# Tail of a decoder-layer kernel: two row sets added by GpSimd for tiles 4 to 8 and by TensorE for tiles 0 to 3, spare blocks that fetch their own rows, and an early square-root table

## The diff under test

Five tiles of the tail (4 to 8) are no longer added by TensorE: GpSimd adds `other` into `rows1` in SBUF with one `tensor_tensor` each, and ScalarE and VectorE read the sum from SBUF. TensorE adds tiles 0 to 3 only, each in its own PSUM banks. The spare blocks' rows: the first two spare blocks still have theirs fetched by the regular turns; the unconditional fetch for a third and fourth, and the fetch for blocks two turns ahead after each spare block, are gone, and a later spare block fetches its own rows inside its branch. ScalarE computes one unused square root of `eps` ahead of the tail. The semaphore `held` is renamed `pool_wrote` and also counts GpSimd's five additions (the renamed lines are left out).

```diff
--- before.py
+++ after.py
@@ -469,6 +469,7 @@
         acc_rows = [y_rows[r0:r0 + NTOK, :] for r0 in ACC]
         other = at(12256, NT, D)
         rows1 = at(30784, NT, D)
+        BY_POOL = 4
         wtab = y_dram.rearrange("b p d -> (b p d) ()")[0:NTOK * 8, :]
         assert NTOK * 8 <= ACC0 * D
 
...
@@ -1663,17 +1664,12 @@
                 return ins
 
             pe.wait_ge(*OTHER_IN[0])
-            for t in range(4):
+            for t in range(BY_POOL):
                 if t == 2:
                     pe.wait_ge(sem("y_ev"), blocks + 2)
                     pe.wait_ge(sem("y_ev2"), blocks + 2)
                 sum_of(t, other, False)
-            for t in range(NT):
-                if t == 4:
-                    pe.wait_ge(*OTHER_IN[4])
-                if t >= 4:
-                    pe.wait_ge(sem("centred"), t - 3)
-                    sum_of(t, other, False)
+            for t in range(BY_POOL):
                 if t in Y_IN:
                     pe.wait_ge(*Y_IN[t])
                 E.do(sum_of(t, rows1, True), sem("summed"))
@@ -2074,13 +2070,18 @@
                             with act.If(i * 2 + 1 < blocks):
                                 spare(i, 1)
 
+            E.step(fn(st4[:, 0, 4:5], eps[:, :], ACT.Sqrt))
             for t in range(NT):
                 n = rows_of(t)
                 s, w = st4[0:n, t % 4, :], other[0:n, t, :]
-                act.wait_ge(sem("summed"), t + 1)
-                if t >= 4:
+                if t < BY_POOL:
+                    act.wait_ge(sem("summed"), t + 1)
+                    z = PS[0:n, 2 * t:2 * t + 2, :]
+                else:
+                    act.wait_ge(sem("pool_wrote"), 4 + t - BY_POOL + 1)
                     act.wait_ge(sem("fin_done"), t - 3)
-                E.step(fn(w.rearrange("p (a b) -> p a b", a=2), PS[0:n, 2 * (t % 4):2 * (t % 4) + 2, :], ACT.Identity, scale=-1.0 / D, accum_out=s[:, 0:1]), sem("totalled"))
+                    z = rows1[0:n, t, :].rearrange("p (a b) -> p a b", a=2)
+                E.step(fn(w.rearrange("p (a b) -> p a b", a=2), z, ACT.Identity, scale=-1.0 / D, accum_out=s[:, 0:1]), sem("totalled"))
                 E.step(fn(w, w, ACT.Square, bias=s[:, 0:1], scale=-float(D), accum_out=s[:, 1:2]))
                 E.do(fn(s[:, 2:3], s[:, 1:2], ACT.Sqrt, bias=eps[0:n, :], scale=1.0 / D), sem("std_done"))
 
@@ -2735,7 +2736,7 @@
                 dve.wait_ge(sem("sl_done"), 2 * i + s + 1)
                 tt(hh_[:, s, :], PS[:, 2 + s, DE:2 * DE], hsl[:, s, :], ALU.mult).then_inc(sem(f"gu_free{s}"), 1)
 
-            def dve_down(i, s, first=False):
+            def dve_down(i, s, first=False, ahead=True):
                 dve.wait_ge(sem("y_mm"), 2 * i + s + 3)
                 if not first:
                     dve.wait_ge(sem(f"yd{s}"), 16 * i)
@@ -2743,7 +2744,8 @@
                 V.tensor_copy(dsts[:, s:s + 1], tokall[:, bass.ds(i * 2 + s, 1)]).then_inc(sem(f"ix{s}"), 1)
                 V.tensor_copy(widx[:, s:s + 1], slotall[:, bass.ds(i * 2 + s + 2, 1)]).then_inc(sem(f"ix{s}"), 1)
                 ts(ysb[:, s, 0:512], PS[:, 4 + 2 * s, :], wrow[:, s:s + 1], None, ALU.mult).then_inc(sem("y_ev2"), 1)
-                rows_T(i + 1, s)
+                if ahead:
+                    rows_T(i + 1, s)
 
             def dve_turn(i, first):
                 for s in range(2):
@@ -2751,9 +2753,11 @@
                 for s in range(2):
                     dve_down(i, s, first)
 
-            def spare(i, s):
+            def spare(i, s, fetched):
+                if not fetched:
+                    rows_T(i, s)
                 dve_up(i, s)
-                dve_down(i, s)
+                dve_down(i, s, ahead=False)
 
             rows_T(0, 0)
             shared_add(NT - 1)
@@ -2764,19 +2768,24 @@
             dve_turn(0, True)
             with dve.Fori(1, NE // 2) as i:
                 dve_turn(i, False)
-            for lo, hi in SPARE:
+            with dve.If(blocks > NE):
+                spare(NE // 2, 0, True)
+                with dve.If(blocks > NE + 1):
+                    spare(NE // 2, 1, True)
+            for lo, hi in ((NE // 2 + 1, SPARE[0][1]),) + SPARE[1:]:
                 with dve.If(blocks > 2 * lo):
                     with dve.Fori(lo, hi) as i:
                         with dve.If(i * 2 < blocks):
-                            spare(i, 0)
+                            spare(i, 0, False)
                             with dve.If(i * 2 + 1 < blocks):
-                                spare(i, 1)
+                                spare(i, 1, False)
 
             for t in range(NT):
                 n = rows_of(t)
                 s, y = st4[0:n, t % 4, :], rows1[0:n, t, :]
                 dve.wait_ge(sem("totalled"), t + 1)
-                E.do(stt(y, PS[0:n, 2 * (t % 4):2 * (t % 4) + 2, :].rearrange("p a b -> p (a b)"), s[:, 0:1], lnw[0:n, 2, :], ALU.add, ALU.mult), sem("centred"))
+                z = PS[0:n, 2 * t:2 * t + 2, :].rearrange("p a b -> p (a b)") if t < BY_POOL else y
+                E.do(stt(y, z, s[:, 0:1], lnw[0:n, 2, :], ALU.add, ALU.mult))
                 dve.wait_ge(sem("std_done"), NT + t + 1)
                 E.step(V.reciprocal(s[:, 3:4], s[:, 2:3]))
                 E.do(stt(y, y, s[:, 3:4], lnw[0:n, 3, :], ALU.mult, ALU.add), sem("fin_done"))
...
@@ -2907,9 +2916,15 @@
                     rows_out(i, s)
                     rows_after_next(i, s)
 
-            def spare(i, s):
-                rows_out(i, s)
-                rows_after_next(i, s)
+            def spare(i, s, fetched):
+                if fetched:
+                    rows_out(i, s, s - 2)
+                else:
+                    pool.wait_ge(sem("xgT_made"), i * 2 + s - 1)
+                    pool.wait_ge(sem(f"ix{s}"), i * 3)
+                    pause_after(i * 4 - 4 + 2 * s)
+                    rows_in(s)
+                    rows_out(i, s, 2 * s - 3)
 
             pool.wait_ge(sem("set_out"), 16 * NT + 32)
             pool.nop().then_inc(sem("paused"), 1)
@@ -2928,17 +2943,25 @@
                 turn(i)
             for s in range(2):
                 rows_out(NE // 2 - 1, s, s)
-            for s in range(2):
-                rows_after_next(NE // 2 - 1, s, 2 + s)
-            for lo, hi in SPARE:
+            with pool.If(blocks > NE):
+                spare(NE // 2, 0, True)
+                with pool.If(blocks > NE + 1):
+                    spare(NE // 2, 1, True)
+            for lo, hi in ((NE // 2 + 1, SPARE[0][1]),) + SPARE[1:]:
                 with pool.If(blocks > 2 * lo):
                     with pool.Fori(lo, hi) as i:
                         with pool.If(i * 2 < blocks):
-                            spare(i, 0)
+                            spare(i, 0, False)
                             with pool.If(i * 2 + 1 < blocks):
-                                spare(i, 1)
+                                spare(i, 1, False)
             for s in range(2):
-                pool.wait_ge(sem(f"xg{s}"), 64 * (NE // 2 + 2))
+                pool.wait_ge(sem(f"xg{s}"), 64 * (NE // 2 + 1))
+            for t in range(BY_POOL, NT):
+                n = rows_of(t)
+                if t in OTHER_IN:
+                    pool.wait_ge(*OTHER_IN[t])
+                pool.wait_ge(*Y_IN[max(m for m in Y_IN if m <= t)])
+                G.tensor_tensor(rows1[0:n, t, :], rows1[0:n, t, :], other[0:n, t, :], ALU.add).then_inc(sem("pool_wrote"), 1)
 
 
 # ---- launch ----
```

More of the change, by code:

```diff
@@ L792, in _ @@
                 gate_up_in(w, w)
-            sp.wait_ge(sem("held"), 4)
+            sp.wait_ge(sem("pool_wrote"), 4)
             for t in range(NT):
@@ L1327, in _ @@
             pe.wait_ge(sem("dp_ready"), 7)
-            pe.wait_ge(sem("held"), 2)
+            pe.wait_ge(sem("pool_wrote"), 2)
             for h4 in range(2):
@@ L2847, in _ @@
                 ins = G.tensor_copy(r, sel_page[0][:, t0:t1, P:2 * P])
-            ins.then_inc(sem("held"), 1)
-            pool.wait_ge(sem("held"), 1)
+            ins.then_inc(sem("pool_wrote"), 1)
+            pool.wait_ge(sem("pool_wrote"), 1)
             pool.wait_ge(sem("dt_done"), 8)
@@ L2856, in _ @@
                 ins = G.tensor_copy(r, sel_page[1][:, t0:t1, P:2 * P])
-            ins.then_inc(sem("held"), 1)
-            pool.wait_ge(sem("held"), 2)
+            ins.then_inc(sem("pool_wrote"), 1)
+            pool.wait_ge(sem("pool_wrote"), 2)
             pool.wait_ge(*SEL_IN[3])
@@ L2861, in _ @@
             pool.wait_ge(sem("mix_mm"), NT)
-            G.memset(wrow[:, :], 0.0).then_inc(sem("held"), 1)
-            G.memset(xg.rearrange("p a b -> p (a b)"), 0.0).then_inc(sem("held"), 1)
-            pool.wait_ge(sem("held"), 4)
+            G.memset(wrow[:, :], 0.0).then_inc(sem("pool_wrote"), 1)
+            G.memset(xg.rearrange("p a b -> p (a b)"), 0.0).then_inc(sem("pool_wrote"), 1)
+            pool.wait_ge(sem("pool_wrote"), 4)
             pool.wait_ge(sem("table_step"), 4)
```

## What the kernel has to compute

```python
def layer_norm(x, g, b):
    xf = x.astype(F32)
    mu = jnp.mean(xf, axis=-1, keepdims=True)
    var = jnp.mean(jnp.square(xf - mu), axis=-1, keepdims=True)
    return ((xf - mu) * lax.rsqrt(var + LN_EPS) * g + b).astype(x.dtype)
...
    x = layer_norm(DN_ALPHA * x + mix, p['ln1_g'], p['ln1_b'])
    B, T, D = x.shape
    ffn = moe(x.reshape(B * T, D), p).reshape(B, T, D)
    return layer_norm(DN_ALPHA * x + ffn, p['ln2_g'], p['ln2_b'])
```

## The kernel as it stood

| | us |
|---|---|
| median time of 3 runs | 2097.43 |
| span of the profiled execution | 2095.3 |
| TensorE busy | 2039.1 (97%) |
| last product of the spare block ends | 2048.1 |
| first tile of `rows1` usable by TensorE | 2061.65 |
| last product of the tail ends (48 from 2067.12, 21.68 us) | 2088.80 |
| last VectorE operation ends | 2093.04 |
| one ScalarE pass over 128x1024, from PSUM / from SBUF | 1.00 / 1.15 |
| one VectorE pass over 128x1024 | 1.28 |

### One profiled run, no edit

One profiled execution on the slowest core, in us unless ns is written; L12 is line 12 of the kernel. 1 busy time (PEld: TensorE's weight loads), 2 busy tenths in 40 slices (PEclk: granted clock), 3 DMA queues, 4 the chain that ended last, 5 costly groups with the idle time before them and its releaser, 6 DMA issues.

```text
span 2095.3 us, 28245 instructions
## 1 busy us (share of the span) xinstructions
PE 2039.1 (97%) x9764; PEld 1270.4 (61%) x9764; DVE 1045.8 (50%) x2076; ACT 580.9 (28%) x1282; POOL 655.8 (31%) x810
## 2 busy tenths in 40 slices
PE   8999999899999999999999999999999999999997
PEld 6454665667788878888885556544444444444442
DVE  3226888753676683454445768533332323232335
ACT  1125777525255451111111220011111111111114
POOL 0004565531000000000000000356666666666562
PEclk9999999899999999999999999999999999999998
DMA  8303000187210111112303325899999999999976
GB/s 232 122 21 112 3 2 2 60 310 298 61 41 23 39 41 42 31 51 89 93 21 142 106 99 199 307 384 364 362 364 362 344 360 347 337 355 364 349 224 244
DMA packets 149281, 382.54 MB, mean 183 GB/s; under 512 B 33171, under 2 KB 91239, under 8 KB 125227
## 3 DMA queue, kind: packets, MB, share of 16 engines
q1 hardware_dynamic: 116163, 295.25, 38.0%
q0 software_dynamic: 30576, 84.40, 13.9%
q10 hardware_dynamic: 2432, 1.41, 0.3%
HBM read 346.73 MB, written 58.00 MB: 193 GB/s over the span
## 4 chain that ended last, share of the span: by engine, by line
PE 81%; DMA 6%; DVE 5%; ACT 3%; issue 3%; SPq 1%; POOL 1%; POOLq 0%; DVEq 0%; ACTq 0%
PE PS L1356 20%; PE PS L1589 19%; PE PS L1600 9%; PE PS L1498 5%; PE PS L1001 5%; DMA arena<-in_w_exp_up 3%; PE PS L1482 3%; PE PS L1039 2%; PE PS L1076 2%; PE PS L890 2%; PE PS L895 2%; PE PS L941 2%; PE PS L1303 1%; PE PS L1537 1%; PE PS L1171 1%
## 5 line engine op out<-in xcount | busy, mean ns | idle before, releaser
L1356 PE MATMUL PS<-arena 128*128 128x258 f32 x2352 | 514.7, 381 | 2.9 <-DVE arena L2482 2.7
L1356 PEld LDWEIGHTS PS<-arena 128*128 128x128 f32 x2352 | 445.6, 190 | 70.2 <-issue 3.1
L1589 PE MATMUL PS<-arena 128*128 128x512 f32 x1040 | 460.2, 595 | 5.2 <-DMA arena<-in_w_exp_up 2.6
L1688 ACT ACTIVATE arena<-PS 128x512 f32<-128x512 f32 (+10 forms) x449 | 192.8, 442 | 624.6 <-PE PS L1356 238.1
L1589 PEld LDWEIGHTS PS<-arena 128*128 128x128 f32 x1040 | 192.5, 190 | 248.4 <-issue 235.2
L2878 POOL DMA_INDIRECT arena<-x_rows,tokall x276 | 277.5, 1005 | 166.4 <-DVE tokall L2717 95.9
L1600 PE MATMUL PS<-arena 128*128 128x512 f32 x520 | 233.9, 592 | 0.5 <-ACT arena L1688 0.5
L2862 POOL MEMSET arena<- 128x2 f32 x1 | 0.1, 100 | 739.1 <-PE PS L1498 739.1
L2736 DVE TENSOR_TENSOR arena<-PS,arena 128x256 f32<-128x256 f32 x65 | 27.6, 425 | 314.1 <-ACT arena L2041 314.1
L1600 PEld LDWEIGHTS PS<-arena 128*128 128x128 f32 x520 | 96.4, 191 | 109.2 <-issue 108.6
L2730 DVE STREAM_TRANSPOSE arena<-arena 128x1024 f32<-128x1024 f32 x67 | 135.8, 2027 | 51.3 <-DMA arena<-x_rows,tokall 50.8
(11 more groups left out here) (344 smaller groups left out, 2342.9 us busy)
## 6 DMA issues: line engine op xcount, KB each, us to landing
arena<-in_w_exp_down SPq DMA_DIRECT2D x65, 1024.0 KB, 32.4
arena<-in_w_exp_gate SPq DMA_DIRECT2D x55, 1024.0 KB, 12.0
arena<-in_w_exp_up SPq DMA_DIRECT2D x55, 1024.0 KB, 31.5
arena<-in_w_in SPq DMA_DIRECT2D x33, 512.0 KB, 5.2
expert_rows<-arena SPq DMA_DIRECT2D x16, 512.0 KB
arena<-in_w_exp_gate SPq DMA_DIRECT2D x10, 768.0 KB, 8.8
arena<-in_w_exp_up SPq DMA_DIRECT2D x10, 768.0 KB, 25.1
arena<-in_x_prompt SPq DMA_DIRECT2D x9, 512.0 KB
```

What stands on the lines that cost most here:

```text
L1356: ins = mm(PS[:, bank, 0:QT], lhs[:, l0 + k, :], right[:, r0 + k, c0:c0 + QT], start=first and k == 0, stop=k == kh - 1, skip_group_check= ...
L1589: ins = mm(PS[:, 2 + s, :].rearrange("p (h n) -> p h n", h=2), xgT[:, s, k, :], chunk(w, k), start=k == 0, stop=k == KT - 1)
L1688: return fn(out, in_, ACT.Copy)
```

## Expected

The prediction took the spare block's rows, delayed by eight needless fetches, and then TensorE's additions as bounds; 1.2 us from fetches plus largely overlapping TensorE and table gains made 4.7 us, giving 2092.7 us, range 2089.8 to 2095.4.

## Timing with the edit

Change in run time: +0.28%.

The changed kernel takes 2102.27 us (median of 8 runs, 2099.37 to 2105.64) against 2097.07 us before (8 runs): a ratio of 1.0028, interval 1.0018 to 1.0037. It is slower, by about 0.3%, where 2092.7 us was forecast; the time lies outside the stated range of 2089.8 to 2095.4 us. The profiled execution of the changed kernel has a span of 2099.6 us.

A forecast was written before the change was run, and what follows sets the result against it.

The forecast's parts named there:

- the sum: Whole tail: 4.7 us gained, 1.2 us from the fetches, the rest from TensorE and the root table, which largely overlap.
- one GpSimd addition should cost about 2.1 us: Tiles 4 to 8: each GpSimd addition takes twice the 1.03 us of 504 elements, so GpSimd stays ahead of ScalarE.
- The rival: Tail: VectorE and GpSimd hinder each other in SBUF, an addition takes 5.5 us, time about 2105 us; slower by over 0.3%: 0.05.
- within 0.3%: Whole kernel: the outcome class of a time within 0.3% of the kernel before, given a chance of 0.70.
- TensorE's bound: Later tiles of the tail: TensorE, busy 21.68 us without a gap, sets 3.1 us a tile; ScalarE needs 2.6 when fed.
- The fetches and the table: Before tile 2: dropped fetches give 1.2 us, the root table 1.28 us; ScalarE starts tile 2 at about 2067.7.

## Review

### Why the prediction was wrong

**The main cause.** The change is slower because GpSimd's five additions and VectorE's passes over tiles 2 to 5, which run at the same time, hold each other up in SBUF, and VectorE had no time to give. With the change, an addition takes 3.24 us and a VectorE pass up to 3.37 us, against 2.33 and 1.28 us when VectorE's tail was held back until the additions were done. The five stretched passes add 7.5 us, and VectorE is on the chain of waits from 2067.7 us to its last pass. The tail, counted from VectorE's scaling of the spare block to VectorE's last pass, grew from 44.4 to 48.1 us. With the additions left out and everything else kept, the kernel took 2093.84 us in place of 2102.27 and the tail 40.8 us. With the layer norm's scale and shift rows in PSUM, so that VectorE reads only one tensor from SBUF for tiles 4 to 8, the additions stayed and the kernel took 2095.36 us. With only the additions moved back to TensorE it took 2096.3 us.

**The step that failed: the sum had nothing for VectorE.** The prediction reckoned that "one GpSimd addition should cost about 2.1 us", so that GpSimd stays ahead of ScalarE, and let ScalarE set the pace of tiles 4 to 8 at 2.75 us each. In that sum VectorE's passes stay as they were. The runs showed in its place 7.5 us more on VectorE, which became the bound of the tail. The 2.1 us itself was near for an addition alone (2.33 us measured). It was taken from eight GpSimd operations between 175 and 387 us, and in the trace none of them runs beside a VectorE operation with two tensors in SBUF. ScalarE was held up by the additions for only 1.0 us in all; tile 8 began on ScalarE at 2087.22, 1.6 us earlier than before, while VectorE's last pass ended 4.4 us later.

**What the profile before already showed.** VectorE spent 1.28 us on each of two passes and 0.16 us on a reciprocal per tile, 2.6 us with their overlaps. The second pass took both its tensors (the row values and the shift row) from SBUF:

```profile
2076.90 1.28 DVE L2779 SCALAR_TENSOR_TENSOR arena<-PS,arena 128x1024 f32<-128x1024 f32 x1
...
2078.30 1.28 DVE L2782 SCALAR_TENSOR_TENSOR arena<-arena 128x1024 f32<-128x1024 f32 x1
```

In the stretch from 2068 to 2080 VectorE was busy 3.93 to 3.96 of every 4 us, as full as ScalarE (3.90). An engine with no idle time passes on every delay.

**The rival was named and under-weighted.** The prediction gave "VectorE and GpSimd hinder each other in SBUF" as the way to end slower, and the mechanism is the one that acted. It was priced as additions of 5.5 us that make the others wait, 2105 us, with a chance of 0.05. Measured, an addition takes 3.24 us, and the price is paid on VectorE: 3.7 us on the tail. The size of the outcome, 0.28% slower, still falls inside the "within 0.3%" that had a chance of 0.70. That is no merit of the forecast, whose range held only faster times.

The Trainium skill's page "SBUF — State Buffer", in the section "SBUF: two separate sides", says that VectorE and GpSimd share one pair of SBUF ports under an exclusive lock, and that a VectorE operation with two SBUF inputs competes for it against a GpSimd operation that reads SBUF. The trace agrees on who meets whom: passes with two SBUF inputs took 1.98 to 3.37 us beside the additions, passes with one input in PSUM 1.27 or 1.28 us. From 2078.34 to 2084.92, where VectorE has two such passes in a row, two VectorE passes and close to two additions go by in 6.58 us, 3.29 us a pair. Apart they would take 1.28 and 2.33 us, 3.61 us a pair, so the two engines nearly take turns, but they overlap by some 0.3 us. Here the measurement decides: the two are not wholly exclusive over their recorded durations.

**TensorE's bound: right in mechanism.** The prediction said that TensorE's additions set the pace of the later tiles and that ScalarE would set it without them. With GpSimd's additions left out, the tail was 3.6 us shorter than before, and ScalarE set the pace with 2.64 us a tile (2.75 had been reckoned; its first pass from SBUF took 1.04 us, not 1.15). That gain exists only in a kernel that leaves the additions out, and even there it is less than the 4.7 us forecast.

**The fetches and the table: 2.5 us counted at tile 2, 0.6 found.** The prediction took 1.2 us for the fetches and 1.28 us for the root table off ScalarE's start of tile 2, from 2070.17 to about 2067.7. It was 2070.22, which is 0.6 us earlier when both are counted from the scaling of the spare block. The table load did leave ScalarE's path, to 2050.39 us, where ScalarE was idle. But ScalarE began tile 0 at 2064.99, 15.7 us after the scaling, where the kernel before had begun it 15.0 us after:

```profile
2063.67 1.02 ACT L2083 ACTIVATE arena<-PS 128x1024 f32<-128x1024 f32 x1 [14.69 <-PE PS L1662]
```

Without the eight needless fetches the last rows were sent 1.62 us after VectorE began to scale them, against 2.84 before, so the issue did move by 1.2 us. But the transfer took 8.43 us in place of 6.46, and the rows landed 10.1 us after the scaling began, against 9.3. What the earlier issue met is the read-back of the odd row set. Its start, before and after:

```profile
2043.40 0.94 SPq L869 DMA_DIRECT2D arena<-expert_rows  x2
2044.78 0.94 SPq L870 DMA_DIRECT2D arena<-expert_rows  x2
```

Before, the rows were sent 8.1 us after it; in the six profiles with the changed fetches 6.0 to 6.4 us after it. In all seven the rows had landed 14.4 to 14.6 us after it. So the landing followed the read-back and not the issue of the rows, and sending them earlier gained nothing. That the transfer waits behind the read-back fits this, but no run took the read-back away, so it is not shown. The read-back itself began 4.4 to 4.7 us before the scaling with the changed fetches, against 5.2 before; why is open. Tile 2 was nevertheless usable 17.8 us after the scaling, against 18.5, but in the repeat of the changed kernel it was 18.5 again, so this gain is not steady.

With the additions back on TensorE the ratio was 0.9991 (0.9981 to 1.0001). Of the 1.5 us by which its tail was shorter, 0.7 us lies in TensorE's last two products, which in the profile before ran at a granted clock of 0.50 and here at 1.00. So fetches and table together are small in either case.

**What stays open.** The medians differ by 5.2 and 5.7 us in two sets of runs and the tails by 3.7 us in both profiles. The intervals of the ratio begin at 3.8 and 3.1 us, so one just excludes 3.7 and the other holds it. With the additions left out, with the scale and shift rows in PSUM, and with the additions on TensorE, the medians lie 3.9, 2.4 and 1.5 us below the kernel before and the tails 3.6, 2.4 and 1.5 us. All three keep the changed fetches and the early table, so these hardly cost anything ahead of the tail. Where the other 1.5 to 2 us of the changed kernel lie isn't settled.

### What to carry to other kernels

Before work goes to an idle GpSimd, ask what VectorE does at that time: if its operations read two tensors from SBUF, the two engines hold each other up, and a VectorE that is already full pays for it. Price the move on every engine that is full in that stretch, not only on the one that was relieved. If the move is wanted all the same, put one of VectorE's two tensors in PSUM: that took the tail from 48.1 to 42.0 us here, and the kernel to 0.9994 (0.9984 to 1.0004) of its time before the change, so it undid the loss without a clear gain.

### What the runs showed of the hardware

- A GpSimd addition of two 128x1024 float32 tensors took 2.33 us with VectorE silent, 3.24 us beside VectorE's two-tensor passes; the 8-row tile took as long as one of 128 rows (with VectorE silent, each of the five took 2.33 or 2.34 us).
- A VectorE pass over 128x1024 took 1.28 us whether its second tensor came from SBUF or PSUM, as long as GpSimd was silent, but beside GpSimd's additions 1.98 to 3.37 us with both tensors in SBUF and 1.27 or 1.28 us with one in PSUM.
- An indirect DMA for a block that does not exist still held GpSimd for 1.0 us; eight of them stood between the last two blocks' results. Taking them away sent the last rows 1.2 us earlier but did not make them land earlier.
- TensorE's last two products over the 8-row tile took 1.74 us where the granted clock was 0.50 and 1.04 us where it was 1.00.
